# Gate-map loop of an expert-retrieval encoder: every second tile of the first expert product made 512 columns wide, with the halves added on VectorE

## What was changed

In each half iteration of the gate-map loop the first of the two tiles (61, 63, ... 123, in both layers) becomes a wide one. ScalarE copies the bank's upper half to `late_low`, VectorE adds it to the lower half ahead of the two map multiplications, and ScalarE's Gelu waits for that sum. ScalarE's three steps for each of the two fourth rows, done one row after the other before, are interleaved with each other and with the last weight split. The wide tile runs the function `wide_columns` of the kernel before.

```diff
@@ -72,6 +72,7 @@
 GATE_SCALE = 2.0 ** 15
 KEEP_WARM = 18
 WIDE, EXP_AT, TURN_AT = 48, 50, 54
+WIDES = WIDE + 32
 FIRST_ONE, SECOND_ONE, LAST_ONE = 16, 28, 44
 TOPK_PER_TILE, TOPK_AHEAD = 2300, 8300
 CONV_BANKS = 3
@@ -289,6 +290,7 @@
         take = cutter(work, 6 * T)
         p_T = take(4, T)
         p_B = take(4 * P).bitcast(F16).rearrange("p (b s d) -> p b s d", b=2, s=4)
+        late_low = g_scratch[:, 3 * (T // 4):3 * (T // 4) + T]
         rstd_row = arena[:, 0:T]
         p_minus, p_minus_key, p_ratio = (g_scratch[:, i * (T // 4):(i + 1) * (T // 4)] for i in range(3))
 
@@ -864,7 +866,7 @@
                     pe.wait_ge(SEM["p_gelu"], it * 4 + (P * lyr + i - 3))
                 wide_columns(i % 4, n, it, 8)
 
-            def hidden(lyr, i, n, it=0, tiles=0):
+            def hidden(lyr, i, n, it=0, tiles=0, both=False):
 
                 if WIDE <= i < WIDE + 2:
                     pe.wait_ge(SEM["p_gelu"], P * lyr + i - 3)
@@ -873,7 +875,10 @@
                 else:
 
                     pe.wait_ge(SEM["p_gelu"], it * tiles + (P * lyr + i - 1))
-                columns(PS[i % 2][:, 0:T], n, it, 8)
+                if both:
+                    wide_columns(i % 2, n, it, 8)
+                else:
+                    columns(PS[i % 2][:, 0:T], n, it, 8)
 
             def values(lyr, i, n, it=0, tiles=0, first=False, last_one=False):
                 pe.wait_ge(SEM["p_ag"], it * tiles + (P * lyr + i + 1))
@@ -920,7 +925,7 @@
                 def hidden_and_maps(it, first=False):
                     for q in (0, 2):
                         for i in (EARLY + 1 + q, EARLY + 2 + q):
-                            hidden(lyr, i, n0 + i, it, 4)
+                            hidden(lyr, i, n0 + i, it, 4, i % 2 == 1)
                         maps4(it, q, first)
                         maps4(it, q + 1, first)
 
@@ -1406,7 +1411,7 @@
                 summed, ahead = [0], [TOPK_AHEAD]
 
                 def sum_tile(i):
-                    dve.wait_ge(SEM["p_low"], WIDE * lyr + i + 1)
+                    dve.wait_ge(SEM["p_low"], WIDES * lyr + i + 1)
                     v = PS[i % 4][:, 0:T]
                     dve.tensor_tensor(v, v, p_T[:, i % 4, :], ALU.add).then_inc(SEM["p_sum"], 1)
 
@@ -1521,6 +1526,12 @@
                     dve.tensor_tensor(row, PS[i % 2][:, 0:T], row, ALU.mult).then_inc(SEM["p_gated"], 1)
                     dve.wait_ge(SEM["p_gated"], it * 4 + ((P - EARLY) * lyr + i - EARLY + 1))
 
+                def sum_late(nth, it=0):
+
+                    dve.wait_ge(SEM["p_low"], it * 2 + (WIDES * lyr + WIDE + nth + 1))
+                    v = PS[1][:, 0:T]
+                    dve.tensor_tensor(v, v, late_low, ALU.add).then_inc(SEM["p_sum"], 1)
+
                 def maps_and_hidden(it, first=False, last=False):
                     for q in (0, 2):
                         for e in range(2):
@@ -1531,6 +1542,8 @@
                             if not last or q < 2:
                                 weighed_keys(it, q + e + 2, first)
                                 second_keys(it, q + e + 2)
+                        if not last or q < 2:
+                            sum_late(q // 2 + 1, it)
                         weigh_maps(it, q)
                         weigh_maps(it, q + 1)
 
@@ -1540,6 +1553,7 @@
                 weigh_hidden(EARLY)
                 weighed_keys(0, 1, True)
                 second_keys(0, 1)
+                sum_late(0)
                 maps_and_hidden(0, True)
                 with dve.Fori(1, T // 16 - 1) as it:
                     maps_and_hidden(it)
@@ -1925,7 +1939,7 @@
 
                 def wide_gelu(i, it=0):
 
-                    act.wait_ge(SEM["p_sum"], it * 4 + (WIDE * lyr + i + 1))
+                    act.wait_ge(SEM["p_sum"], it * 4 + (WIDES * lyr + i + 1))
                     act.activation(row_of(i, it), PS[i % 4][:, 0:T], ACT.Gelu).then_inc(SEM["p_gelu"], 1)
 
                 def wide(i, it=0):
@@ -1979,16 +1993,61 @@
                     act.wait_ge(SEM["p_dist"], it * 8 + (T // 2 * lyr + 2 * q + 2))
                     copy(low, high, p_ratio[:, nth]).then_inc(SEM["p_hotS"], 1)
 
+                def keep_low(i, it):
+
+                    split_half(n0 + i + 2, 0, it, 8)
+                    act.wait_ge(half_used, it * 8 + 2 * (n0 + i + 1))
+                    copy(late_low, PS[1][:, T:2 * T]).then_inc(SEM["p_low"], 1)
+                    split_half(n0 + i + 2, 1, it, 8)
+
+                def gelu_of_sum(nth, it):
+
+                    act.wait_ge(SEM["p_sum"], it * 2 + (WIDES * lyr + WIDE + nth + 1))
+                    act.activation(PS[1][:, 0:T], PS[1][:, 0:T], ACT.Gelu).then_inc(SEM["p_gelu"], 1)
+
+                def gelu_of_bank(i, it):
+
+                    act.wait_ge(half_used, it * 8 + 2 * (n0 + i + 1))
+                    act.activation(PS[0][:, 0:T], PS[0][:, 0:T], ACT.Gelu).then_inc(SEM["p_gelu"], 1)
+
+                def row_steps(it, q):
+
+                    nth = bass.ds(it * 4 + q, 1)
+                    high, low = (p_A[:, 4 * (q % 2) + 3, e, :] for e in range(2))
+
+                    def distance():
+                        act.wait_ge(SEM["p_mapps"], it * 16 + (T * lyr + 4 * q - 4))
+                        act.activation(high, iota, ACT.Abs, bias=p_minus_key[:, nth]).then_inc(SEM["p_dist"], 1)
+
+                    def weigh():
+                        act.wait_ge(SEM["p_dist"], it * 8 + (T // 2 * lyr + 2 * q + 1))
+                        act.activation(high, high, ACT.Relu, bias=p_T[:, 2, bass.ds(it * 16 + (4 * q + 3), 1)],
+                                       scale=p_minus[:, nth]).then_inc(SEM["p_dist"], 1)
+
+                    def rest():
+                        act.wait_ge(SEM["p_dist"], it * 8 + (T // 2 * lyr + 2 * q + 2))
+                        copy(low, high, p_ratio[:, nth]).then_inc(SEM["p_hotS"], 1)
+
+                    return distance, weigh, rest
+
                 def hidden_and_rows(it, first=False, last=False):
                     for q in (0, 2):
-                        for i in (EARLY + 1 + q, EARLY + 2 + q):
-                            if isinstance(it, int):
-                                late(4 * it + i)
-                            else:
-                                late(i, it)
-                        if not last or q < 2:
-                            weighed_row(it, q + 2, first)
-                            weighed_row(it, q + 3, first)
+                        i1, i2 = EARLY + 1 + q, EARLY + 2 + q
+                        rows_follow = not last or q < 2
+                        keep_low(i1, it)
+                        split_half(n0 + i2 + 2, 0, it, 8)
+                        gelu_of_sum(q // 2, it)
+                        gelu_of_bank(i2, it)
+                        if rows_follow:
+                            (distance, weigh, rest), (distance_2, weigh_2, rest_2) = row_steps(it, q + 2), row_steps(it, q + 3)
+                            distance()
+                        split_half(n0 + i2 + 2, 1, it, 8)
+                        if rows_follow:
+                            weigh()
+                            distance_2()
+                            rest()
+                            weigh_2()
+                            rest_2()
 
                 act.wait_ge(SEM["p_Tsb"], lyr + 1)
                 weighed_row(0, 0, True)
```

## The program it belongs to

```python
def _peer(h, w_q, sub_keys, u_tab, v_tab):      # 16384 experts, 8 heads, top 16 of each
    q = (ht @ w_q).reshape(n_tok, PEER_HEADS, 2, PEER_HALF)
    s = jnp.einsum('thpd,hpkd->thpk', q, sub_keys)
    s_top, i_top = lax.top_k(s, PEER_TOPK)
    ...                                          # best 16 of the 16 x 16 sums: expert, gate
    gate = jax.nn.softmax(best, axis=-1)
    act = jax.nn.gelu(jnp.einsum('thkd,td->thk', u_tab[eb], xb), approximate=False) * gb
    return jnp.einsum('thk,thkd->td', act, v_tab[eb])
```

## The kernel as it stood

| what | value |
|---|---|
| time, median of 3 runs | 2110.17 us (2110.07 to 2111.22) |
| profiled execution, its own time | 2114.71 us |
| its span in the profile | 2112.9 us |
| TensorE busy | 98% of the span |
| VectorE busy | 73% |
| ScalarE busy | 62% |
| GpSimd busy | 49% |
| chain of work that ended last: TensorE's share | 93% |

### One profiled run, no edit

How to read it: one execution, slowest core, us unless ns; L and a number is a source line. 1 busy time by engine, 2 the same in 40 slices (tenths; PEclk the granted TensorE clock), 3 DMA queues, 4 the chain that set the end, 5 groups by cost and what they waited for, 6 DMA issues and landing times.

```text
span 2112.9 us, 44567 instructions
## 1 busy us (share of the span) xinstructions
PE 2070.6 (98%) x13424; PEld 1861.9 (88%) x13424; DVE 1532.4 (73%) x3477; ACT 1311.0 (62%) x2755; POOL 1037.2 (49%) x831
## 2 busy tenths in 40 slices
PE   7999899999999999999999999999999999999998
PEld 6979888899999988888899888888999998888886
DVE  4775437898888777777767672478888886777776
ACT  6765466767777544444477875667677774444444
POOL 5752578987777400000067458799877772000000
PEclk9999999999999999999999999999999999999999
DMA  5420255655544566566645325465544446666664
GB/s 169 160 71 21 92 168 170 185 183 166 154 155 153 184 196 191 194 192 191 196 135 169 97 83 189 159 191 188 182 156 158 154 154 189 190 197 191 193 192 148
DMA packets 94163, 343.68 MB, mean 163 GB/s; under 512 B 10720, under 2 KB 10784, under 8 KB 93696
## 3 DMA queue, kind: packets, MB, share of 16 engines
q1 hardware_dynamic: 92880, 338.21, 50.6%
q0 software_dynamic: 912, 4.07, 0.6%
q10 hardware_dynamic: 288, 0.34, 0.1%
HBM read 341.53 MB, written 1.05 MB: 162 GB/s over the span
## 4 chain that ended last, share of the span: by engine, by line
PE 93%; ACT 3%; DVE 2%; POOL 1%; issue 1%; DMA 0%; DVEq 0%; ACTq 0%; POOLq 0%
PE bank L378 91%; DMA small<-in_ssd_d 0%; PE bank L558 0%; ACT w_hi L1606 0%; ACT arena L1606 0%; ACT arena L1633 0%; POOL arena L2135 0%; DVE arena L1147 0%; POOL arena L2126 0%; POOL w_lo L2047 0%; PE bank L480 0%; ACT L1845 0%; ACT L1828 0%; POOL small L2040 0%; PE bank L640 0%
## 5 line engine op out<-in xcount | busy, mean ns | idle before, releaser
L2047 POOL TENSOR_TENSOR w_lo<-ring,w_hi 128x512 fp32r<-128x512 f32 x744 | 950.7, 1301 | 606.7 <-ACT w_hi L1606 597.2
L1606 ACT ACTIVATE w_hi<-ring 128x512 fp32r<-128x512 f32 x1280 | 801.2, 629 | 500.6 <-PE bank L378 493.2
L378 PE MATMUL bank<-hT,w_hi 128*128 128x256 f32 (+1 forms) x4384 | 975.2, 311 | 6.5 <-POOL w_lo L2047 6.0
L378 PEld LDWEIGHTS bank<-hT,w_hi 128*128 128x128 f32 x4384 | 715.9, 191 | 55.5 <-POOL w_lo L2047 4.6
L378 PE MATMUL bank<-hT,w_lo 128*128 128x256 f32 x2688 | 758.1, 282 | 0.0
L1050 DVE TENSOR_TENSOR w_lo<-ring,w_hi 128x512 fp32r<-128x512 f32 x536 | 378.1, 705 | 193.5 <-ACT w_hi L1606 186.4
L378 PEld LDWEIGHTS bank<-hT,w_lo 128*128 128x128 f32 x2688 | 513.4, 191 | 0.0
L378 PE MATMUL bank<-w_hi,p_ag_hi 128*128 128x512 f32 x1024 | 398.4, 389 | 0.0
L378 PE MATMUL bank<-w_lo,p_ag_hi 128*128 128x512 f32 x1024 | 398.4, 389 | 0.0
L378 PE MATMUL bank<-w_hi,p_ag_lo 128*128 128x512 f32 x1024 | 398.4, 389 | 0.0
L378 PEld LDWEIGHTS bank<-w_hi,p_ag_lo 128*128 128x128 f32 x1024 | 192.3, 188 | 40.2
(11 more groups left out here) (263 smaller groups left out, 1857.6 us busy)
## 6 DMA issues: line engine op xcount, KB each, us to landing
ring<-in_peer_u SPq DMA_DIRECT2D x256, 512.0 KB, 3.5
ring<-in_peer_v SPq DMA_DIRECT2D x256, 512.0 KB, 3.5
ring<-in_peer_wq SPq DMA_DIRECT2D x32, 512.0 KB, 3.5
ring<-in_gdn_qkv SPq DMA_DIRECT2D x24, 512.0 KB, 3.5
ring<-in_ssd_xbc SPq DMA_DIRECT2D x24, 512.0 KB, 3.5
ring<-in_ssd_z SPq DMA_DIRECT2D x16, 512.0 KB, 3.5
ring<-in_ssd_out SPq DMA_DIRECT2D x16, 512.0 KB, 3.4
ring<-in_gdn_z SPq DMA_DIRECT2D x8, 512.0 KB, 3.5
```

The costliest lines, as they stand in the source:

```text
L378: return pe.matmul(o, w, r, start=first, stop=last)
L1606: return act.activation(o, i, ACT.Copy, scale=scale)
L2047: pool.tensor_tensor(w_part[1][:, s, :], ring[:, n % RING, hf * 512:(hf + 1) * 512], w_part[0][:, s, :].bitcast(F32), ALU.subtract).then_i ...
```

## Timing with the edit

The edit cost 0.82% of the run time.

| | before | after |
|---|---|---|
| time, median of 6 runs | 2110.69 us (2107.86 to 2113.79) | 2129.78 us (2127.64 to 2131.89) |
| ratio to before | | 1.0082, 95% interval 1.0071 to 1.0093 |
| span of the profiled execution | 2112.9 us | 2128.6 us |
| gate-map stage, layer 0: first row step of VectorE to first split for the second product | 486.8 to 707.4: 220.6 us | 482.5 to 711.2: 228.7 us |
| the same, layer 1 | 1526.8 to 1748.4: 221.6 us | 1533.8 to 1764.1: 230.3 us |

The changed kernel is slower by 0.82%, which on 2110.7 us is 17.3 us. The two gate-map stages together are 16.8 us longer in the profiled executions, whose spans differ by 15.7 us, so the loss arises there. The loops alone, read from VectorE's first Gelu multiplication in the loop to its first one behind it, are 8.6 and 8.8 us longer.

What follows compares the result with a forecast made beforehand. TensorE paced the gate-map loop at 6.72 us per half; VectorE, at 6.88, would take over. 0.16 us more in each of 64 halves is 10 us, less about 1 us absorbed by buffers: 2119 us expected, between 2104 and 2129.

Steps and rivals of the forecast that it cites:

- TensorE gains only 0.06 us a wide tile, 3.8 us in all: Gate-map loop, TensorE: a wide tile takes 2.82 us instead of 2.88, one per half, saving 3.8 us in all.
- The pace passes from TensorE to VectorE: Gate-map loop: VectorE would need 6.88 us per half, over TensorE's 6.66, so VectorE sets the pace.
- VectorE had 0.26 us per half to spare, the idle time that ended with TensorE: Gate-map loop: of VectorE's 20.1 us idle in 140, only 5.5 us is slack; its loop needs 6.46 us per half.
- The addition takes 0.42 us: VectorE, gate-map loop: one more addition per half, sized like the 128x256 multiplication that takes 0.42 us.
- 64 halves, less about 1 us that buffers absorb: Gate-map halves of both layers: 0.16 us more in each of 64 is 10 us, less about 1 us before TensorE stalls.
- The other side: the addition fits into VectorE's own 0.7 us of gaps per half: Rival, gate-map loop: VectorE's gaps hold the addition, TensorE keeps the pace, saving 3.8 us brings about 2106 us.
- ScalarE has room: Gate-map loop: ScalarE can take one more copy per wide tile, its row steps spread to avoid waiting for one another.

## Looking back

### Why the prediction had the direction and about half the size

**The main cause of the outcome.** In the gate-map loop VectorE was already as long as TensorE, and the change put one more addition per half iteration on it. An addition costs VectorE 0.33 us, from its start to the start of the next instruction. An iteration of two halves grew from 13.50 to 14.13 us in the first layer and from 13.58 to 14.24 us in the second. Over the 14 loop iterations of each layer that is 8.6 and 8.8 us in the trace, 17.5 us together, against 17.3 us measured (ratio 1.0082). The addition put alone into the old kernel, where nothing in the loop depends on it, costs the same: 2127.98 us against 2112.77, ratio 1.0077. The changed kernel without the addition loses nothing (ratio 0.9985).

- *TensorE gains only 0.06 us a wide tile, 3.8 us in all.* Right in kind, too small in size: eight steps of a wide tile took 2.78 us in the changed kernel and eight of a narrow one 2.87, so a wide tile gains about 0.1 us. What the kernel gains by it shows only where VectorE doesn't hold it up. With VectorE relieved of half of the comparisons that make the second keys' one-hot rows, and so part of the computation left out, the changed kernel ran in 0.9968 of the time before, 6.8 us less, and its two gate-map stages, at 218.1 and 217.6 us against 220.6 and 221.6, were 6.5 us shorter.

- *The pace passes from TensorE to VectorE.* Right for the first layer. In the second the pace seems to have been VectorE's before the change: its iteration took 13.58 us, and VectorE's own serial work alone takes 13.56 us there, the iteration of the changed kernel without the addition, where the same products took TensorE no more than 13.50 us in the first layer. In the changed kernel TensorE starts a wide tile 0.14 us after the end of the VectorE multiplication that frees its bank (611.20 against 611.06), and VectorE has only its own gaps left.

- *VectorE had 0.26 us per half to spare, the idle time that ended with TensorE.* This is the step that failed, and the term that was mis-sized. VectorE's own serial work in an iteration is 14.13 us less two additions of 0.33 us, 13.47 us, and with the addition taken out again an iteration did take 13.47 us. Before it was 13.50 us: 0.03 us to spare in two halves, not 0.52, and 0.02 us in the second layer. The idle time named after TensorE would have been there without TensorE: the gap ahead of the row steps was 0.29 and 0.23 us with TensorE as its end, and 0.29 and 0.20 us in the changed kernel with VectorE's own multiplication as its end. So the gap has a floor that the engine makes itself here, and only what lies above it was slack.

- *The addition takes 0.42 us.* That is its recorded duration (0.42), but the next instruction starts 0.33 us after it. The Trainium skill, "Perfetto Trace Analysis", section "Optimizing Scalar/DVE Operations", says that a recorded latency holds a write acknowledgement that overlaps the next instruction; the trace agrees, with 0.09 us of overlap here. This error and the one on the slack worked against each other: 0.42 - 0.26 = 0.16 us a half was forecast, and 14.13 - 13.50 = 0.63 us an iteration, 0.315 us a half, was measured. That the forecast came as near as half is in part luck.

- *64 halves, less about 1 us that buffers absorb.* Only the 56 halves inside the loops lost time, 17.5 us. Ahead of and behind the loops the stages changed by 0.3 us at most, though additions stand there too: from the first row step to the loop 22.5 and 22.1 us before, 22.3 in both layers after; behind it 9.3 before and 9.0 after. VectorE's gaps are shorter there, which may be why these halves absorb their addition; that was not tried by itself. The 1 us had no reading behind it.

- *The other side: the addition fits into VectorE's own 0.7 us of gaps per half.* Wrong. Idle time between VectorE's own instructions stayed (19.0 us in 140 us, 20.1 before) and took nothing in, not even an addition that nothing waits for.

- *ScalarE has room.* Right. With its row steps in the old order the changed kernel took 2129.32 us, ratio 1.0076: while VectorE sets the pace the interleaving does not bear on the time. The profile's hint that late low weights from GpSimd ended 7.7 us of the weight loads' idle time misled: with the old order the same 7.7 us stood under another name, and the run without the addition, with the new order, had none of the loss.

The sum was 2119 us, 9 us above the kernel before; the change cost 17.3. The median, 2129.78 us, lies just above the range given, 2104 to 2129; by the ratio on the median of before that the forecast started from, 2110.17 us, it is 2127.5 us and inside it.

### What to carry to other kernels

Before work moves from the engine that is busy all the time to another one, measure the other's serial pace, not its busy share: instruction starts over one loop iteration, its own gaps counted as work. Here VectorE, busy 119.8 of 140 us, had 0.03 us to spare in 13.50 in one layer and 0.02 in 13.58 in the other. The idle time ahead of an instruction counts as slack only by what it exceeds the same gap where the engine waits for itself; and an exchange of 0.1 us on one engine for 0.33 us on another pays only where that other has the 0.33 us.

### What the runs showed that was not expected

In the loop of the first layer VectorE's gaps ahead of its multiplications stay the same in every kernel: 0.54 us ahead of the first of an iteration and 0.24 us ahead of that of the second half, in the kernel before, in the changed one, with the addition alone and with VectorE relieved. In the second layer the first is 0.63 us, again in the kernel before, the changed one and with VectorE relieved. In the changed kernel 17.6 us of gaps in 20 halves ended with something other than TensorE: some 0.9 us of a half of 7.0 us is thus, it seems, the engine's own time though no instruction is recorded as busy in it.

At least the gaps ahead of the row steps belong to the loop. In the copy of the same steps written out ahead of it, the row steps start 0.04 us after the multiplication has ended (494.25 against 493.79 + 0.42), where they start 0.19 us or more after it in the loop:

```profile
493.79 0.42 DVE L1526 TENSOR_TENSOR arena<-bank,arena 128x256 f32<-128x256 f32 x1
494.25 1.27 DVE L1505 SCALAR_TENSOR_TENSOR p_A<-bank,work 128x256 f16<-128x256 f32 x3
```

What in the loop makes them was not tried.

The name of what ended a wait changes while the wait does not: the 0.54 us stood once under VectorE's map multiplication and once under ScalarE's Gelu, the 7.7 us of weight loads once under GpSimd and once under "issue". In a loop where several engines end within a few tenths of a microsecond, only taking a candidate away told which one counted.
